# Eight accumulator banks and high parts first in the opening block of an eight-core encoder layer

### What is the reference?

```python
u = rms_norm(x, norm_mix_g)
q, k, v, bg, cg, hv = split(u @ w_in)            # six parts, each 512 wide
s = (q * 64**-0.5) @ k.T + bias[bucket(key - query)]   # 4 heads, two maps each
a = softmax(s[0]) - lam * softmax(s[1])
att = rms_norm(a @ v, subln_g) * (1 - lam_init)
conv = bg * short_conv(cg * hv, conv_w)          # 3 taps over positions
x = x + concat(att, conv) @ w_out
z = rms_norm(x, norm_ffn_g)
x = x + (silu(z @ w_gate) * (z @ w_up)) @ w_down
out = rms_norm(x, final_g)
```

### Which lines change?

Five edits go together.

- **Start.** The gain load leaves SP's queue for ScalarE's. The first w_k load gets its own semaphore, so that x's first high part waits for x and the gain alone.
- **Block 0.** For the first five slices (`SLICED`) TensorE first does all high by high matmuls of the slice, four of keys and four of values, then the eight key corrections, then the eight value corrections. Value tiles 0 and 1 live in banks 6 and 7 (`value_bank`), tiles 2 and 3 in banks 4 and 5. Then slices 5 to 7 follow bank by bank: values 0 and 1, keys 0, statistics, keys 1, spread, keys 2 and 3, bias chunks 0 and 1, values 2 and 3. VectorE makes the low part of w_k before that of x.
- **Values out of banks 6 and 7.** ScalarE copies tiles 0 and 1 into SBUF (`v_unscaled`) before statistics and spread use the banks; their high and low parts are made from the copy.
- **Bias chunks** 2 to 4 stand behind the keys of slices 1, 3 and 5 of block 1.
- **Units.** The outer taps of the last conv group go from the own tiles to unit 2, its product from unit 0 to unit 2, its high part to unit 2 and its low part to unit 3. The reciprocal of unit 7 goes ahead of the second group of unit 6. The low parts of w_out 2 and 3 go behind the last group of unit 6 and the first of unit 7. The second half of the last head's values is loaded behind the last four w_out rows.

```diff
+SLICED = 5
...
+        v_unscaled = at(STAGE + 28 * K, "v_unscaled", [P, 2, ATT])
...
+        def value_bank(n):
+            return banks[:, 6 + n] if n < 2 else v_bank[n % 2]
...
                 sp.dma_start(x_raw[0][:, kt], x_blocks[0, :, kt]).then_inc(first_loaded[kt], 16)
-                sp.dma_start(wk_raw[:, kt], w_k[:, kt]).then_inc(first_loaded[kt], 16)
-                if kt == 0:
-                    sp.dma_start(gain[:, :], norm_mix_g).then_inc(gain_loaded, 16)
+                sp.dma_start(wk_raw[:, kt], w_k[:, kt]).then_inc(first_loaded[kt] if kt else first_wk_loaded, 16)
...
             load_v(3, 0)
-            load_v(3, 1)
             sp.wait_ge(scores_ready, 4 * UNITS)
             for n in range(4, KT):
                 load_w_out(n)
+            load_v(3, 1)
...
+            nc.scalar.dma_start(gain[:, :], norm_mix_g).then_inc(gain_loaded, 16)
...
-                act.wait_ge(first_loaded[kt], 32)
+                act.wait_ge(first_loaded[kt], 32 if kt else 16)
...
+                if kt == 0:
+                    act.wait_ge(first_wk_loaded, 16)
...
+            def move_v(n):
+                act.wait_ge(v_done, n + 1)
+                nc.scalar.activation(v_unscaled[:, n], value_bank(n), ACT.Copy).then_inc(v_moved, 1)
+
+            move_v(0)
+            move_v(1)
             split_x(1, 0)
-            keep_row(0)
             v_hi(0, 0)
             v_hi(0, 1)
+            keep_row(0)
             split_k(0)
+            split_x(1, 1)
             keep_bias(0)
             keep_bias(1)
-            split_x(1, 1)
             v_hi(0, 2)
+            v_hi(0, 3)
+            split_x(1, 2)
             keep_bias(2)
-            split_x(1, 2)
-            v_hi(0, 3)
+            split_x(1, 3)
             keep_bias(3)
             keep_bias(4)
-            split_x(1, 3)
...
-                if u == 0:
+                if u == 2:
                     conv_hi(CONV_GROUPS - 1)
...
             for kt in range(KT):
-                if kt:
-                    dve.wait_ge(first_squared, kt + 1)
-                    x_lo(0, kt)
                 dve.wait_ge(wk_hi_ready, kt + 1)
                 nc.vector.tensor_tensor(wk[1][:, kt], wk_raw[:, kt], wk[0][:, kt].bitcast(FP32), ALU.subtract).then_inc(wk_lo_ready, 1)
-                if kt == 0:
-                    dve.wait_ge(first_squared, 1)
-                    x_lo(0, 0)
+                dve.wait_ge(first_squared, kt + 1)
+                x_lo(0, kt)
...
-                if n >= HEADS:
+                if n >= HEADS and n != OWN_TILES - 2:
                     outer_taps(n)
...
                     split_group(u, g)
-                    if g == 1 and 0 < u < UNITS - 1:
+                    if u == 2 and g == 1:
+                        outer_taps(OWN_TILES - 2)
+                    if g == 1 and 0 < u < UNITS - 2:
                         recip(u + 1)
-                    if u == 0 and g == 0:
+                    if u == 2 and g == 2:
                         conv_tile(OWN_TILES - 1)
                     if u + 2 < UNITS:
                         add_bias(u + 2, g)
-                    elif u + 2 == UNITS and g < GROUPS - 1:
-                        split_w_out(g + 1)
+                    elif u + 2 == UNITS and g == 0:
+                        split_w_out(1)
+                        recip(UNITS - 1)
+                    elif u + 2 == UNITS and g == GROUPS - 1:
+                        split_w_out(2)
+                    elif u + 1 == UNITS and g == 0:
+                        split_w_out(3)
...
-                    if u == 0 and g == 3:
+                    if u == 3 and g == 3:
                         conv_lo(CONV_GROUPS - 1)
...
+            def first_passes(kt):
+                pe.wait_ge(x_hi_ready, kt + 1)
+                pe.wait_ge(wk_hi_ready, kt + 1)
+                for h in range(HEADS):
+                    nc.tensor.matmul(k_bank[h], wk[0][:, kt, h * P:(h + 1) * P], x_part[0][0][:, kt], start=(kt == 0), stop=False)
+                if kt:
+                    pe.wait_ge(wv_hi_ready, kt + 1)
+                    for n in range(4):
+                        nc.tensor.matmul(value_bank(n), x_part[0][0][:, kt, n * P:(n + 1) * P], wv[0][:, kt], start=False, stop=False)
...
+            for kt in range(SLICED):
+                first_passes(kt)
+                sliced_keys(kt)
+                sliced_values(kt)
...
+            rest_of_values(0)
+            rest_of_values(1)
+            rest_of_keys(0)
+            pe.wait_ge(v_moved, 1)
+            stats_of(0)
+            rest_of_keys(1)
+            pe.wait_ge(v_moved, 2)
+            spread_of(0)
+            rest_of_keys(2)
+            rest_of_keys(3)
             bias_chunk(0)
             bias_chunk(1)
-            values_of(0, 2)
-            bias_chunk(2)
-            values_of(0, 3)
-            bias_chunk(3)
-            bias_chunk(4)
+            rest_of_values(2)
+            rest_of_values(3)
             for b in range(1, BLOCKS):
                 for kt in range(KT):
                     if kt == KT - 2:
                         stats_of(b)
                     keys_kt(b, kt)
+                    if b == 1 and kt in (1, 3, 5):
+                        bias_chunk(2 + kt // 2)
...
                 elif g == 0:
-                    pe.wait_ge(conv_m_ready, CONV_GROUPS)
+                    tile_read(OWN_TILES - 2)
...
                 pe.wait_ge(o_sq_ready, 2 * h + 2)
+                if h == 0:
+                    pe.wait_ge(conv_m_ready, CONV_GROUPS)
```

More of the change, by code:

```diff
@@ L944, in v_lo @@
                 dve.wait_ge(v_hi_ready, n + 1)
[L945 removed]
+                source = v_unscaled[:, n] if n < 2 else v_bank[n % 2]
+                nc.vector.scalar_tensor_tensor(v_part[1][:, tt], source, rstd_col[:, n:n + 1],
                                                v_part[0][:, tt].bitcast(FP32), ALU.mult, ALU.subtract).then_inc(v_lo_ready, 1)
@@ L1226, in _, with sliced_keys, sliced_values, keys_kt @@
         def _(pe):
-            def keys_kt(b, kt):
+            def first_passes(kt):
[7 more added lines that the diff above has]
+                        nc.tensor.matmul(value_bank(n), x_part[0][0][:, kt, n * P:(n + 1) * P], wv[0][:, kt], start=False, stop=False)
+            def sliced_keys(kt):
+                pe.wait_ge(wk_lo_ready, kt + 1)
+                for h in range(HEADS):
+                    nc.tensor.matmul(k_bank[h], wk[1][:, kt, h * P:(h + 1) * P], x_part[0][0][:, kt], start=False, stop=False)
+                pe.wait_ge(x_lo_ready, kt + 1)
+                for h in range(HEADS):
+                    nc.tensor.matmul(k_bank[h], wk[0][:, kt, h * P:(h + 1) * P], x_part[0][1][:, kt], start=False, stop=False)
+            def sliced_values(kt):
+                for n in range(4):
+                    for i, (x, w) in enumerate(PASSES):
+                        if kt and i == 0:
+                            continue
+                        if n == 0 and w:
+                            pe.wait_ge(wv_lo_ready, kt + 1)
+                        elif n == 0 and i == 0:
+                            pe.wait_ge(wv_hi_ready, kt + 1)
+                        nc.tensor.matmul(value_bank(n), x_part[0][x][:, kt, n * P:(n + 1) * P], wv[w][:, kt],
+                                         start=(kt == 0 and i == 0), stop=False)
+            def keys_kt(b, kt, heads=range(HEADS)):
                 pe.wait_ge(x_lo_ready, KT * b + kt + 1)
@@ L1230, in keys_kt @@
                     pe.wait_ge(wk_lo_ready, kt + 1)
-                for h in range(HEADS):
+                for h in heads:
                     if kt == 0 and b:
@@ L1244, in values_kt @@
                 for i, (x, w) in enumerate(PASSES):
-                    last = nc.tensor.matmul(v_bank[n % 2], x_part[b % 2][x][:, kt, tt * P:(tt + 1) * P], wv[w][:, kt],
+                    last = nc.tensor.matmul(value_bank(n), x_part[b % 2][x][:, kt, tt * P:(tt + 1) * P], wv[w][:, kt],
                                             start=(kt == 0 and i == 0), stop=(kt == KT - 1 and i == 2))
@@ L1312, in own_spread_out, with rest_of_values, rest_of_keys @@
                 last.then_inc(own_spread, 1)
-            pe.wait_ge(x_hi_ready, 1)
-            pe.wait_ge(wk_hi_ready, 1)
-            for h in range(HEADS):
-                nc.tensor.matmul(k_bank[h], wk[0][:, 0, h * P:(h + 1) * P], x_part[0][0][:, 0], start=True, stop=False)
-            for kt in range(KT):
-                if kt < KT - 1:
-                    keys_kt(0, kt)
-                if kt == KT - 2:
-                    stats_of(0)
-                if kt == KT - 1:
-                    spread_of(0)
-                    pe.wait_ge(x_lo_ready, KT)
-                pe.wait_ge(wv_lo_ready, kt + 1)
-                for tt in range(2):
-                    values_kt(0, tt, kt)
-            keys_kt(0, KT - 1)
+            for kt in range(SLICED):
+                first_passes(kt)
+                sliced_keys(kt)
+                sliced_values(kt)
+            def rest_of_values(tt):
```

(18 more changed lines are left out.)

16 lines of the change are left out of this document (9 added, 7 removed).

### Where does the old version spend its time?

How to read it: one execution, slowest core, us unless ns; L and a number is a source line. 1 busy time by engine, 2 the same in 40 slices (tenths; PEclk the granted TensorE clock), 3 DMA queues, 4 the chain that set the end, 5 groups by cost and what they waited for, 6 DMA issues and landing times.

```text
span 540.7 us, 6830 instructions; the slowest of 8 cores (536.1 to 540.7 us)
## 1 busy us (share of the span) xinstructions
PE 525.5 (97%) x2677; PEld 440.8 (82%) x2677; DVE 300.8 (56%) x403; ACT 256.7 (47%) x374; POOL 147.5 (27%) x112
## 2 busy tenths in 40 slices
PE   8799999999999999999999989999999999999995
PEld 7687788888888889999788878788888888888883
DVE  1966805754315354468979956726645545378231
ACT  4765504453113455555687828446344354276121
POOL 0521600527100221558789881220000000000000
PEclk9899999999999999999999999999999999999998
DMA  7990851380619859897978498149445554386111
GB/s 166 251 254 19 235 222 37 118 309 3 156 27 284 318 161 328 237 292 239 316 239 233 122 280 299 76 165 319 176 162 196 221 199 156 155 300 180 65 39 39
DMA packets 42391, 102.67 MB, mean 190 GB/s; under 512 B 4020, under 2 KB 20404, under 8 KB 37684
## 3 DMA queue, kind: packets, MB, share of 16 engines
q1 hardware_dynamic: 42072, 101.72, 58.7%
q10 hardware_dynamic: 288, 0.52, 0.3%
HBM read 84.37 MB, written 17.86 MB: 189 GB/s over the span
## 4 chain that ended last, share of the span: by engine, by line
PE 85%; DVE 4%; issue 4%; ACT 2%; DMA 2%; POOL 2%; SPq 0%; POOLq 0%; DVEq 0%
PE banks L1556 22%; PE banks L1245 16%; PE banks L1237 16%; PE banks L1581 8%; PE banks L1358 8%; PE banks L1384 4%; PE banks L1409 3%; PE banks L1434 2%; DMA wk_raw<-in_w_k 2%; PE banks L1395 2%; DVE exp L1021 1%; PE banks L1565 1%; DVE a_t_lo L1034 1%; ACT exp L680 1%; DVE w_out_lo L1083 1%
## 5 line engine op out<-in xcount | busy, mean ns | idle before, releaser
L1556 PE MATMUL banks<-gate_up_hi,z_t_hi 128*128 128x512 f32 x176 | 70.6, 401 | 0.0
L1556 PE MATMUL banks<-gate_up_hi,z_t_lo 128*128 128x512 f32 x176 | 69.0, 392 | 0.0
L1556 PE MATMUL banks<-gate_up_lo,z_t_hi 128*128 128x512 f32 x176 | 68.8, 391 | 0.0
L1134 DVE TENSOR_TENSOR gate_up_lo<-gate_up_raw,gate_up_hi 128x2048 fp32r<-128x2048 f32 x21 | 48.1, 2291 | 31.1 <-ACT gate_up_hi L781 31.1
L863 DVE SCALAR_TENSOR_TENSOR x_lo<-x_raw,gain,x_hi 128x512 fp32r<-128x512 f32 x32 | 41.7, 1333 | 21.2 <-ACT sq L551 16.0
L1237 PE MATMUL banks<-x_hi,wk_hi 128*128 128x512 f32 x124 | 49.6, 400 | 3.0 <-DVE wk_lo L877 3.0
L534 POOL TENSOR_TENSOR row_rstd<-row_mean,neg_half 128x1 f32<-128x1 f32 x4 | 2.2, 549 | 180.3 <-DVE row_mean L1218 178.1
L1245 PE MATMUL banks<-wv_hi,x_hi 128*128 128x512 f32 x128 | 51.2, 400 | 0.0
L1237 PE MATMUL banks<-x_lo,wk_hi 128*128 128x512 f32 x128 | 50.8, 397 | 0.2 <-DVE x_lo L863 0.2
L1237 PE MATMUL banks<-x_hi,wk_lo 128*128 128x512 f32 x128 | 50.9, 398 | 0.0
L1245 PE MATMUL banks<-wv_lo,x_hi 128*128 128x512 f32 x128 | 50.2, 392 | 0.0
(11 more groups left out here) (166 smaller groups left out, 1210.8 us busy)
## 6 DMA issues: line engine op xcount, KB each, us to landing
gate_up_raw<-in_w_gate_up SPq DMA_DIRECT2D x22, 1024.0 KB, 7.6
w_down_raw<-in_w_down SPq DMA_DIRECT2D x22, 512.0 KB, 5.4
w_own_raw<-in_w_own SPq DMA_DIRECT2D x16, 512.0 KB, 6.8
k_stacked<-k_stacked SPq DMA_DIRECT2D x8, 1024.0 KB, 11.9
x_raw<-in_x_blocks SPq DMA_DIRECT2D x12, 512.0 KB, 7.9
window<-bias_vectors SPq DMA_DIRECT2D x4, 1088.0 KB, 9.6
k_stacked<-k_hi SPq DMA_DIRECT2D x8, 512.0 KB, 5.3
k_stacked<-k_lo SPq DMA_DIRECT2D x8, 512.0 KB, 7.0
```

Source lines behind the costliest of these rows:

```text
L1134: nc.vector.tensor_tensor(gu[c % 3][1][:, four], gu_raw[c % 3][:, four], gu[c % 3][0][:, four].bitcast(FP32), ALU.subtract).then_inc(gu_lo ...
L1556: last = nc.tensor.matmul(banks[:, idx % 4], z_t[z][:, kt, t * P:(t + 1) * P], gu[c % 3][w][:, kt], start=(kt == 0 and i == 0), stop=(kt = ...
```

### What were the times without the change?

| | us |
|---|---|
| median of 3 runs | 542.92 |
| lowest, highest | 542.16, 560.15 |
| the profiled execution | 542.5 |
| its longest span (core 4) | 540.7 |
| its shortest span (core 7) | 536.1 |
| TensorE busy on core 4 | 525.5 |
| VectorE busy | 300.8 |
| ScalarE busy | 256.7 |
| GpSimd busy | 147.5 |

### What was predicted before the run?

TensorE, busy nine tenths or more in nearly all slices, was the bound. Core 3: 539.8 - 0.5 - 2.7 + 0.6 + 0.05 - 1.2 = 536.05; with 1.8 around it 537.9, called 538.0; range 535.0 to 542.5.

### What happened to the run time?

The kernel now needs 0.87% less time.

The changed kernel takes 537.6 us (median of 4 runs, 537.5 to 537.8) against 542.2 of the kernel before in the same call; the ratio is 0.9913, with a 95% interval of 0.9893 to 0.9932. That is no change by the 2% mark and 0.9% faster by the interval. In a later call it came to 0.9912 (0.9879 to 0.9946). Executions in which a die ran at a lower clock are left out of every comparison and median here, and where the trace of a kernel is of such an execution (values in two banks only, gain back on SP's queue) only the six cores at the usual clock are read.

A forecast was written before the change was run, and what follows sets the result against it.

The forecast's parts named there:

- Wait at slice 1 and clock: Block 0, second slice: TensorE's 2.96 us wait on core 4 (2.7 on core 3) goes, with core 4's 1.6 clock loss.
- Start: First matmul: moving the gain load lets x's first split start sooner; 0.5 us won, bounds 0 and 0.7.
- Slice 7: End of block 0's loads: slack of some 5 us becomes about nothing; no stall taken, bound +1 us.
- rival C: First reader of slice 7: loads set block 0's end; low part 3.3 us late gives 542.9, no faster; chance 0.06.
- Value copies, shorter chain: Block 0's end: ScalarE's two copies hidden, bound +0.7 us; about 12 us from statistics to block 1, cost 0.
- rival A: VectorE's contended list makes block 1 wait about 3 us, or slice 7 is 1 to 2 late; 541, chance 0.14.
- Bias chunk: Block 1, before its statistics: TensorE waits for the last chunk's copy; +0.6 us, bounds +0.3 and +1.6.
- Conv group: Attention units 0 to 3: 0.35 us won in unit 0, 0.4 lost through the taps; net +0.05, bounds -0.35 and +2.0.
- Units 6 and 7: Last attention units: earlier reciprocal and moved w_out corrections remove the 1.63 us GpSimd wait; net -1.2, bounds 0 and -1.6.
- Loads: Last half of the values, loaded behind four w_out loads, arrives before its first reader; cost 0, bound +1 us.
- In the feed-forward part nothing waits, so what is won before is kept: Feed-forward part, after the attention units: no waits there, so earlier gains reach the end whole; no loss priced.
- Core 3 as the slowest: Whole kernel: core 3 at 536.05 us ends after core 4 at 535.05 and sets the time.

### Why was the prediction right, and where not?

The time (538.0 against 537.6) and the two stages came out; several terms did not, and they cancelled, so that the nearness of the time is in part luck. Core 3, from which it was built up, came 0.9 under its forecast (535.1 for 536.05), core 4 0.8 over (535.8 for 535.05). The last step to 538.0 does not follow either: 537.9 and the 0.4 make 538.3, and the 0.4 comes from a median of three runs with 560.15 among them; in the call of the result the kernel before took 542.2.

- *Wait at slice 1 and clock*: right in place and size. With the 0.5 of the chunk, core 4's stretch fell by 3.9 where -3.0 - 1.6 + 0.6 = -4.0 stood: TensorE's idle time in it by 2.4 (3.2 to 0.8), its busy time by 1.5. The run with the passes together shows that eight banks without the order bring the wait back, and that the lower clock comes behind the wait; that it comes on one core and not on another with the same wait stays unexplained.
- *Start*: mis-sized. 0.5 on every core; measured 0.3 on core 4 and nothing in the mean (7.77 to 7.82). I took the wait for the gain as the whole wait. Behind it stood w_k's load, whose landing the rows of ScalarE hid as long as the split of x came first.
- *Slice 0's values*: a step that I left out. On core 4 slice 0 took 6.4 us, where it takes 5.5 on cores that wait for nothing in it; in the later call core 0 waited 1.4 for w_v's high part alone. Core 3 of before paid some of this already.
- *Slice 7*: slack "about nothing" was 0.6 on core 0 and 1.7 on core 4, and no stall came. With one slice less rival C is there.
- *Value copies, shorter chain*: hidden, as priced. The 3 us of rival A are a slip: fourteen operations at 1.8 make 25.2 us against the 17.5 (12 + 5.5) that there were, 7.7 late; the lengths that ran left 3.4 of slack. VectorE's value pair, which now reads SBUF, took 1.95 against 1.40 from PSUM, less than the up to 1.1 each that I had allowed for by the rule of the Trainium skill (SBUF — State Buffer, who interferes with whom): GpSimd's addition beside it had 0.7 left to run. The 3.4 of slack covered it.
- *Bias chunk*: +0.6 predicted, 0.5 measured.
- *Conv group*: +0.05 predicted, +0.1 by the stage, though not term by term. Unit 0 won 0.2 of the 0.35: on all eight cores TensorE goes on 7.53 us after its start instead of 7.73, and the wait of 0.8 there is as long as before. The taps took the 1.0 assumed and cost the 0.4 priced: the first turn of unit 3 comes 24.17 us after that start instead of 23.94, behind a wait of 0.3 on GpSimd. With the group back in unit 0 both are as before (7.73 and 23.94). Shorter waits that came and went make up the rest.
- *Units 6 and 7*: -1.2 predicted, -1.85 in the mean, outside the bounds of 0 and -1.6. The 0.4 to be given back by the displaced corrections did not come: no wait of TensorE names them. The reasoning that each half of the edit brings a part was wrong, as the run with the early reciprocal alone shows.
- *Loads*: no core of the changed kernel waits for the last half of the values, as priced.
- *"In the feed-forward part nothing waits, so what is won before is kept"*: wrong. Core 4 lost 1.1 there (0.8 of it the wait on the gate weights) and 0.4 in the units, to loads that land late. The gate loads are issued with TensorE's progress (320.45 on core 4, 325.57 before), so they moved along. What went, I take it, is their slack on cores whose loads run slowly, since units 6 and 7 take 1.85 less; no run separates this from the order of the loads.
- *Core 3 as the slowest*: wrong. It won 3.2 in the first stretch where 2.1 was priced (short waits of 0.2 to 0.3 in slice 0 that I had left out are part of it), and core 4's late loads made core 4 last.

### What carries over to other kernels?

Before pricing an earlier start or a shorter stage, list for each input the landing time against the time when it will be wanted; what was hidden by a few microseconds becomes the next wait, on the slowest core first. Where two engines share a stretch and one waits for the other, move both halves of the order together: the early producer alone made things worse by 1.1 us here. And read small edits in the stages of all cores, where 0.1 us can be seen, not in the time of the slowest.

### What did the hardware show?

- The first loads differ much from core to core. Between 5 and 9 us after the start, the DMA engines moved 100 to 106 GB/s on cores 0 and 4 of the changed kernel and 244 GB/s on core 6, with busy shares of 0.73 to 0.94 each; the first matmul came between 6.5 and 10.0 over the cores of all runs.
- The granted clock fell behind some waits and not behind others of the same length. In block 0, of the thirteen cores that waited 1.9 to 3.9 us in all for one line (kernel before, passes together, four slices), most of it in one piece, nine show a clock of 0.94 to 0.97 over 8.4 to 61.3 us and four show 1.00; the other eleven cores of these kernels waited 1.5 at most, and all show 1.00. While it was lower, a matmul took 0.63 by the record, 0.43 from start to start, at 1.2 GHz; on the full clock 0.39 and 0.23. In the kernel with the early reciprocal alone all eight cores waited 2.5 to 2.6 in two pieces between 310 and 320 us, and two of them show 0.83 and 0.85 there, six 1.00. What decides stays open.
